# Query tiles as products of rounded halves, and a shorter list of ranked sums, in a PEER step kernel

## The diff under test

Query tiles 2 to 15 of each layer go through the same split as the tiles of u (`split_tile`); tiles 0 and 1 stay in full precision. `x_hi` and `x_lo` are made in two parts. VectorE emits three lower halves before the first head, paces all the others from head 0 on, by 2000 columns while they are query tiles. The list of sums has 112 places (4 x 16 and 12 x 4) instead of 256; a place is taken apart by more arithmetic (`ranks`). The one-hot buffers lie over `S`. Groups are 16 sets and 17 tiles, so that gates begin at hidden tile 60; choices are turned after 55 tiles, exponentials made at tile 38.

```diff
+LONG = 4
+NCAND = LONG * TOPK + (TOPK - LONG) * LONG
-GROUP_S, GROUP_U = 8, 9
+GROUP_S, GROUP_U = 16, 17
+WHOLE_Q = 2
+SPLIT_Q = 16 - WHOLE_Q
+PACE_Q = 2000
-TURN_AT = 51
-EXP_AT = 28
+TURN_AT = 55
+EXP_AT = 38
...
+def lowers_before(layer):
+    return (SPLIT_Q + 2 * P) * layer + SPLIT_Q
...
-        cand = A(2 * 256, 2, 256)
-        cand2 = A(2 * 256, 2, 256)
-        eqs = [A(PH * 256, PH, 256) for _ in range(2)]
+        cand = A(2 * NCAND, 2, NCAND)
+        cand2 = A(2 * NCAND, 2, NCAND)
+        eqs = [S_flat[:, k * PH * 256:(k + 1) * PH * 256].rearrange("p (h n) -> p h n", h=PH) for k in range(2)]
...
                 for g in range(16 + 1):
-                    if g < 16:
+                    if g < WHOLE_Q:
...
+                    elif g < 16:
+                        if g == WHOLE_Q:
+                            pe.wait_ge(xlo_ready, layer + 1)
+                        split_tile(layer, g - 16, g % 2)
...
+            def split_tile(layer, n, b):
+
+
+                take(b)
+                pe.wait_ge(lo_ready, lowers_before(layer) + n + 1)
+                wt = (upper_of(n), lower_of(TILES[f"peer{layer}"] + n))
+                for c in range(DC):
+                    for k, (i, j) in enumerate(PASSES):
+                        last = mm(ps[:, b, 0:T], wt[i][:, c * P:(c + 1) * P], x_half[j][:, c, :],
+                                  c + k == 0, c == DC - 1 and k == 2)
+                last.then_inc(tile_used, 1)
...
+            def candidates(out, first, second, rows):
+
+
+                split, short = LONG * TOPK, TOPK - LONG
+                tt(out[:, 0:split].rearrange("p (a b) -> p a b", b=TOPK),
+                   first[:, 0:LONG].unsqueeze(2).broadcast_to([rows, LONG, TOPK]),
+                   second.unsqueeze(1).broadcast_to([rows, LONG, TOPK]), ALU.add)
+                return tt(out[:, split:NCAND].rearrange("p (a b) -> p a b", b=LONG),
+                          first[:, LONG:TOPK].unsqueeze(2).broadcast_to([rows, short, LONG]),
+                          second[:, 0:LONG].unsqueeze(1).broadcast_to([rows, short, LONG]), ALU.add)
+
+            def ranks(ab):
+
+
+                a, b, at = ab[:, 0], ab[:, 1], ab[:, 2]
+                own(v.scalar_tensor_tensor(a, b, float(LONG - TOPK), a, ALU.add, ALU.max))
+                own(v.tensor_scalar(b, a, float(LONG), float(LONG * (TOPK - LONG)), ALU.mult, ALU.add))
+                own(v.scalar_tensor_tensor(b, a, float(TOPK), b, ALU.mult, ALU.min))
+                own(tt(b, at, b, ALU.subtract))
...
-                pace(2 * 400)
+                pace(2 * (NCAND + 280))
...
+                    v.tensor_copy(abf[:, i, 2, :], pos)
                     v.tensor_scalar(abu[:, i, 0, :], pos, 4, None, ALU.logical_shift_right)
-                    own(v.tensor_scalar(abu[:, i, 1, :], pos, 15, None, ALU.bitwise_and))
-                    own(v.tensor_copy(abf[:, i], abu[:, i]))
-                    pace(1200)
+                    own(v.tensor_scalar(abu[:, i, 1, :], pos, 2, None, ALU.logical_shift_right))
+                    own(v.tensor_copy(abf[:, i, 0:2], abu[:, i, 0:2]))
+                    ranks(abf[:, i])
+                    pace(2400)
...
-                w.next(xhi_ready)
-                tt(x_lo[:, :], xnbuf, x_hi[:, :].bitcast(F32), ALU.subtract).then_inc(xlo_ready, 1)
-                v.tensor_copy(keys8, C("iota").unsqueeze(2).broadcast_to([P, P, OHT]))
+                for i in range(2):
+                    part = slice(i * DC * T // 2, (i + 1) * DC * T // 2)
+                    w.next(xhi_ready)
+                    last = tt(x_lo[:, part], xnbuf[:, part], x_hi[:, part].bitcast(F32), ALU.subtract)
+                last.then_inc(xlo_ready, 1)
...
+                    step = PACE_Q if split[0] < 0 else PACE
+                    while work[0] >= step:
+                        work[0] -= step
+                        next_lower()
+
+                for _ in range(WHI):
+                    next_lower()
+                v.tensor_copy(keys8, C("iota").unsqueeze(2).broadcast_to([P, P, OHT]))
                 for h in range(PH):
+                    assert split[0] + 16 > min(2 * h + 2, 15)
                     w.next(s_copied, 2)
-                    if h == 5:
-                        pace(WHI * PACE)
-                    choose_head(h, pace if h >= 5 else no_pace)
+                    choose_head(h, pace)
...
+                upper(-SPLIT_Q)
                 for g in range(17):
...
-                    if 16 - WHI <= g < 16:
-                        upper(g - (16 - WHI))
+                    if g == 0:
+                        for e in range(1, WHI):
+                            upper(e - SPLIT_Q)
+                    if WHOLE_Q <= g < 16:
+                        upper(g - 16 + WHI)
```

More of the change, by code:

```diff
@@ L940, in choices @@
                 last.then_inc(for_dve, 1)
+            def split_tile(layer, n, b):
[7 more added lines that the diff above has]
+                last.then_inc(tile_used, 1)
             def experts(layer):
                 u0 = TILES[f"peer{layer}"]
-                lo0, s0, h0 = 2 * P * layer, NSETS * layer, P * layer
+                lo0, s0, h0 = lowers_before(layer), NSETS * layer, P * layer
                 parts = lambda e: (upper_of(e), lower_of(u0 + e))
-                pe.wait_ge(xlo_ready, layer + 1)
                 marks[layer] = list(taken)
                 def hidden(n):
[L952 to L960, removed]
+                    split_tile(layer, n, n % 4)
                 def gate_set(i):
@@ L1714, in choose_head @@
                        for i in range(2) for k in range(2)], pace)
[L1715 removed]
                 for i in range(2):
[L1717 to L1719 removed]
+                    last = candidates(cand[:, i], v16[:, i, 2 * h], v16[:, i, 2 * h + 1], P)
                 own(last)
[L1721 removed]
+                pace(2 * (NCAND + 280))
                 top16([(ts16[:, i, h], posu[:, i, h], cand[:, i], cand2[:, i]) for i in range(2)], pace)
@@ L1726, in choose_samples @@
                 top16([(v16s[:, k], i16su[:, k], Ss[:, k], Ss2[:, k]) for k in range(2)], pace)
-                shape = [SR, TOPK, TOPK]
-                own(tt(cands.rearrange("p (a b) -> p a b", a=TOPK), v16s[:, 0].unsqueeze(2).broadcast_to(shape),
-                       v16s[:, 1].unsqueeze(1).broadcast_to(shape), ALU.add))
+                own(candidates(cands, v16s[:, 0], v16s[:, 1], SR))
                 pace(400)
@@ L1746, in gates @@
                 tt(ts16s, ts16s, smaxs.broadcast_to([SR, TOPK]), ALU.subtract).then_inc(gate_in, 1)
+                v.tensor_copy(abfs[:, 2], posus)
                 v.tensor_scalar(abus[:, 0], posus, 4, None, ALU.logical_shift_right)
-                own(v.tensor_scalar(abus[:, 1], posus, 15, None, ALU.bitwise_and))
-                own(v.tensor_copy(abfs, abus))
-                pace(600)
+                own(v.tensor_scalar(abus[:, 1], posus, 2, None, ALU.logical_shift_right))
+                own(v.tensor_copy(abfs[:, 0:2], abus[:, 0:2]))
+                ranks(abfs)
+                pace(1200)
                 def one_hot(i, k):
@@ L1805, in peer @@
                 row_norm(f"norm_ffn{layer}")
-                w.next(xhi_ready)
-                tt(x_lo[:, :], xnbuf, x_hi[:, :].bitcast(F32), ALU.subtract).then_inc(xlo_ready, 1)
-                v.tensor_copy(keys8, C("iota").unsqueeze(2).broadcast_to([P, P, OHT]))
+                for i in range(2):
[3 more added lines that the diff above has]
+                last.then_inc(xlo_ready, 1)
                 u0 = TILES[f"peer{layer}"]
-                lo0, s0, h0, p0 = 2 * P * layer, NSETS * layer, P * layer, (P - LEAD_U) * layer
+                lo0, s0, h0, p0 = lowers_before(layer), NSETS * layer, P * layer, (P - LEAD_U) * layer
                 hid, sets, done = marks[layer], marks["sets", layer], marks["done", layer]
-                split, work = [0], [0]
+                split, work = [-SPLIT_Q], [0]
                 def lower(e, it=0):
@@ L1819, in lower, with next_lower @@
                        ALU.subtract).then_inc(lo_ready, 1)
-                def no_pace(cols):
-                    pass
+                def next_lower():
+                    if split[0] < TURN_AT + WHI:
+                        lower(split[0])
+                        split[0] += 1
                 def pace(cols):
                     work[0] += cols
[L1827 to L1831, removed]
+                    step = PACE_Q if split[0] < 0 else PACE
[5 more added lines that the diff above has]
+                v.tensor_copy(keys8, C("iota").unsqueeze(2).broadcast_to([P, P, OHT]))
                 for h in range(PH):
+                    assert split[0] + 16 > min(2 * h + 2, 15)
                     w.next(s_copied, 2)
-                    if h == 5:
-                        pace(WHI * PACE)
-                    choose_head(h, pace if h >= 5 else no_pace)
+                    choose_head(h, pace)
                 w.next(s_copied)
@@ L2456, in peer @@
```

(6 more changed lines are left out.)

17 lines of the change are left out of this document (9 added, 8 removed).

## What the kernel has to compute

```
q = (xb @ w_q)                              # 16 groups of 128: 8 heads x 2 halves
s = einsum(q, sub_keys)                     # 128 scores for each group
s1, i1 = top_k(s[:, :, 0], 16); s2, i2 = top_k(s[:, :, 1], 16)
cand = s1[..., :, None] + s2[..., None, :]  # 256 sums
top_s, top_pos = top_k(cand, 16)            # 16 experts of 16384 for each head
gate = softmax(top_s)
act = gelu(u_tab[experts] . xb)
out = sum(gate * act * v_tab[experts])
```

## Where the time went without the edit

| | us |
|---|---|
| median of 3 runs | 2641.36 |
| lowest, highest | 2639.98, 2645.32 |
| span of the profiled execution, first to last instruction | 2637.8 |
| query stage of layer 0, in the trace | 351.23 to 416.52 |
| hidden tiles of layer 0 and their gates | 416.52 to about 828 |
| tiles of v of layer 0 | to about 1190 |
| the same three in layer 1 | 1783.67, about 1849, about 2262, about 2625 |

### Profiler output for the unedited kernel

The page is one execution under the profiler, slowest core; times in us unless marked ns, Lnnn a source line. Parts: engine busy times, 40 slices in busy tenths (PEclk is TensorE's granted clock), DMA queues, the critical chain, the costliest instruction groups (busy, mean ns, idle before and its releaser), DMA issues.

```text
span 2637.8 us, 54662 instructions
## 1 busy us (share of the span) xinstructions
PE 2579.1 (98%) x19336; PEld 2280.9 (86%) x19336; DVE 1788.1 (68%) x3581; ACT 1311.9 (50%) x2640; POOL 257.2 (10%) x359
## 2 busy tenths in 40 slices
PE   8988899999999999999999999999999999999998
PEld 6777689999998887877799999978999999888786
DVE  4735569968897555553677777738996889655554
ACT  1344224457776444443455555522446777544443
POOL 0035100000000100000013333310000000100000
PEclk9999999999999999999999999999999999999999
DMA  5321044554445656557013333323555444565653
GB/s 174 119 72 36 16 144 161 178 174 153 160 153 176 223 188 213 188 183 252 21 30 92 92 92 90 93 93 124 172 175 166 160 153 160 194 208 188 215 190 121
DMA packets 112868, 382.08 MB, mean 145 GB/s; under 512 B 17465, under 2 KB 21818, under 8 KB 112130
## 3 DMA queue, kind: packets, MB, share of 16 engines
q1 hardware_dynamic: 94706, 324.40, 37.1%
q0 software_dynamic: 17936, 54.67, 6.8%
HBM read 373.94 MB, written 5.06 MB: 144 GB/s over the span
## 4 chain that ended last, share of the span: by engine, by line
PE 91%; DVE 5%; issue 1%; ACT 1%; DMA 0%; DVEq 0%; POOL 0%; SPq 0%; ACTq 0%; POOLq 0%
PE ps L827 90%; DVE arena L1632 2%; DVE ring_lo L1632 1%; ACT arena L2430 1%; DVE arena L1636 1%; DVE arena L1761 1%; PE ps L1171 0%; PE ps L893 0%; PE ps L1176 0%; ACT L2430 0%; DVE arena L1647 0%; DMA cst<-in_consts 0%; DVE xbuf L1632 0%; ACT w_hi L2430 0%; DVE arena L1650 0%
## 5 line engine op out<-in xcount | busy, mean ns | idle before, releaser
L1632 DVE TENSOR_TENSOR ring_lo<-ring,w_hi 128x1024 fp32r<-128x1024 f32 x512 | 625.8, 1225 | 413.8 <-ACT w_hi L2430 409.0
L2430 ACT ACTIVATE arena<-ps 128x256 f32<-128x256 f32 (+24 forms) x995 | 411.1, 431 | 750.4 <-PE ps L827 689.0
L2430 ACT ACTIVATE w_hi<-ring 128x1024 fp32r<-128x1024 f32 x512 | 542.4, 1059 | 364.3 <-PE ps L827 353.8
L827 PE MATMUL ps<-x_hi,w_hi 128*128 128x264 f32 x2048 | 592.0, 289 | 2.9 <-DVE ring_lo L1632 2.9
L827 PE MATMUL ps<-x_hi,ring_lo 128*128 128x264 f32 x2048 | 581.7, 284 | 0.0
L827 PE MATMUL ps<-x_lo,w_hi 128*128 128x264 f32 x2048 | 581.7, 284 | 0.0
L827 PE MATMUL ps<-w_hi,h_lo 128*128 128x512 f32 x1024 | 406.5, 397 | 0.0
L827 PE MATMUL ps<-w_hi,h_hi 128*128 128x512 f32 x1024 | 403.8, 394 | 1.1 <-issue 1.1
L827 PE MATMUL ps<-ring_lo,h_hi 128*128 128x512 f32 x1024 | 401.0, 392 | 0.0
L827 PEld LDWEIGHTS ps<-x_hi,w_hi 128*128 128x128 f32 x2048 | 386.3, 189 | 4.3 <-issue 4.3
L827 PEld LDWEIGHTS ps<-x_lo,w_hi 128*128 128x128 f32 x2048 | 386.2, 189 | 0.0
(11 more groups left out here) (176 smaller groups left out, 2551.7 us busy)
## 6 DMA issues: line engine op xcount, KB each, us to landing
ring<-in_wstream SPq DMA_DIRECT2D x608, 512.0 KB, 3.3
arena<-in_cache_t POOLq DMA_DIRECT2D x128, 128.0 KB, 2.3
arena<-in_cache_n POOLq DMA_DIRECT2D x128, 128.0 KB, 2.3
arena<-in_mla_w POOLq DMA_DIRECT2D x1, 3072.0 KB, 10.3
arena<-in_state POOLq DMA_DIRECT2D x4, 512.0 KB, 4.0
out_wkv_s<-arena POOLq DMA_DIRECT2D x4, 512.0 KB, 4.6
arena<-in_cache_t SPq DMA_DIRECT2D x128, 16.0 KB, 1.8
arena<-in_consts SPq DMA_DIRECT2D x1, 1536.0 KB
```

The lines of the kernel that those rows point to most:

```text
L827: return nc.tensor.matmul(out, lhsT, rhs, start=start, stop=stop, **kw)
L1632: return v.tensor_tensor(out, a, b, op)
L2430: return nc.scalar.activation(out, in_, func, **kw)
```

## Measured

Faster: a run takes 0.59% less time than it did.

The changed kernel takes 2627.93 us (median of 4 runs, 2623.17 to 2629.99), the kernel before 2641.43: ratio 0.9941, 95% interval 0.9928 to 0.9954. Run again, beside the kernel before and with the experiments, it took 2628.6 against 2639.48, ratio 0.9959 (0.9947 to 0.9971): 10.9 us less, where the first timing has 13.5.

A forecast was written before the change was run, and what follows sets the result against it. TensorE was taken as the bound, with VectorE right behind in one stretch. Each layer -7.6 + 1.2 = -6.4 us, two layers -12.8, so 2628.6 us on the median; range 2623 to 2635, with rivals C and A 2620 to 2639.

The forecast's parts named there:

- TensorE's part: Query stage: a split tile's period falls from 4.01 to 3.47 us, 7.6 us saved a layer over 14 tiles, bounds 6.0 to 9.1.
- the argument from rows 6: Query stage: earlier profile has the first short product behind exact ones 0.23 us ahead of the next, not 0.12; 0.11 added.
- 121 or 112.5 ns: Time of one short product on TensorE: 121 ns by the measured rows, 112.5 by the skill's rule; the forecast used 121.
- Rival C: Query stage: short product takes 0.111 us, no extra for the switch; 11.3 us won a layer, 2618.8 us; chance 0.07.
- VectorE's part: VectorE, per layer: 16.1 us of lower halves and 3.6 of gates added, heads save 12; 7.7 us more, still keeping up.
- Rivals A and B: VectorE starves TensorE over the heads: A, head stays 10.2 us, 2638.8, chance 0.11; B, head 10.6, 2646.2, chance 0.06.
- The added stall: Samples and gates: TensorE waits longer for VectorE, 1.2 us more a layer, between 0 and 3.
- Turn, gates, start: Choices ready at 554, 15 us before the turn; gate stage nothing in sum; x_lo ends about 2 us earlier.
- D: Gate stage falls to VectorE if its turn grows past 3.45 us; about no gain; chance 0.03.
- The margin of the exponentials: ScalarE makes the exponentials after tile 38, VectorE wants them at lower half 42; about 4 tiles (11 us) to spare.

The follow-up runs named there:

- pace2600: The changed kernel with a lower half of a query tile each 2600 columns instead of 2000; 2641.37 us, ratio 1.0008 to the kernel before.
- narrow_only: The kernel before with only the list of 112 sums and its arithmetic on places, query tiles whole; 2640.83 us, ratio 1.0007.
- wide: The changed kernel with the old list of 256 sums, all else of the change kept; 2618.54 us, ratio 0.9921 to the kernel before.
- one_part: The changed kernel with x_hi and x_lo made in one piece each; 2631.40 us, ratio 0.9959 to the kernel before.

## Looking back

### Why the prediction was right, step by step

**Sign and size.** Forecast 2628.6, measured 2627.93. The mechanism is as forecast: TensorE's time for the query tiles, less some of it lost again behind the choices. That the number is so near is in part luck. Of the stages alone I had -12.8 us and the traces show -13.9, by two terms that were off and partly cancel: 3.0 us more won in the query stages, 1.8 more lost behind them. And the difference of the medians was 13.5 us once and 10.9 the other time.

**TensorE's part, mis-sized.** I took 3.47 us for the new period, with 0.11 for the switch after exact products. It is 3.36. The first short product is there with 0.09 more to the next, but it starts 0.09 sooner behind the scores (0.36 for 0.45, whether exact or short products lie ahead of them). Nothing is added: 0.65 x 14 = 9.1 in a layer, the bound I had given, and 9.06 measured. I had counted the distance on one side of the first short product alone. What the argument from rows 6 lacked was the distance on its other side.

**121 or 112.5 ns.** The short products kept to 24 in 2.91 us. The Trainium skill (TensorE: Matmul & The Clock Gate, Back-to-back issue gap) gives its formula, 112.5 ns by my estimate, for a single product apart, and says that in a stream the weight loads count too; these 24 have a weight load each in the trace, so that the formula was not the one for them. Rival C falls with the 121 ns.

**VectorE's part.** The head came out at 8.56 for my 8.7, the four sums at 0.63 for 0.75. Rivals A and B fall: FIND_INDEX8 on 112 columns takes 270 ns for 419. The estimate of 0.86 for four sums from the Trainium skill (VectorE: DVE Perf Modes, The TRN2 errata) is near their lengths, which are 220 and 202 ns on average, 0.84 for the four; but here they overlap and take 0.63.

**The added stall.** Forecast 1.2 us in a layer, between 0 and 3; the stretch behind the query stage is 1.35 longer in layer 0 (817.91 - 405.19 against 827.89 - 416.52) and 2.9 in layer 1. Its place was right, the 4.2 us behind the last lower half that comes before the end of the choices. What I hadn't is the clock: 1.5 us in layer 1.

**Turn, gates, start.** Choices forecast at 554, in the trace at 550; not a limit, as said. The gate stage has no wait, D falls. The first lower half comes 2 us earlier for the tokens' two parts, as counted, and that is worth 0.96 us of TensorE by the run that takes it away. The margin of the exponentials, which I put at four tiles or 11 us, is half of that: ScalarE begins its table load for them at 517.59 and VectorE comes to them at 523.33, 5.7 us later. My count was right, 42 lower halves of hidden tiles were out by then, but VectorE is ahead of TensorE by about two tiles there, and I hadn't taken that off. pace2600 uses the rest up.

**What I didn't see.** The lower halves keep up with either list, since the counter grows with the columns. I had the short list as a condition for the gain. It isn't one, as long as the turn is at 55. With it the choices end some six tiles ahead of the turn, where TensorE still wants lower halves, and the stages are 2.8 us (layer 0) and 4.4 (layer 1) longer than with the wide list, whose choices end at the turn.

### What to carry to other kernels

When an engine is fed by another through work put in between by hand, ask of each stretch without such work where the fed engine stands when it comes, not how much time there is in all. A saving on the engine beside the bound was worth nothing by itself (narrow_only); here its only use was to allow an earlier turn, and by the earlier end of the choices it cost 2.8 and 4.4 us a layer against wide. Compare the stages in two traces, not only medians, when other stages scatter by more than what is sought.

### What the runs showed of the hardware

The clock of TensorE fell to half for some 3 us after it had stood for 2.0 us in layer 1 (0.50 in the stretch 1977.4 to 1980.4); that cost 1.5 us more than the wait itself. The fall began over a microsecond after the products had started again, so that it doesn't stand in the wait's own rows. With a stand of 3.8 us the clock fell in both layers, before the products started again. After stands of 2.0 us it also stayed at 1.00 (layer 0 of the same traces, both layers of one_part), so that the length of the stand alone doesn't decide.

Four exact products of 128 columns take 0.36 us to the start of the next product where that is a short one, and 0.45 where it is an exact one; the short one is then 0.09 further from its successor than others are, and nothing is added in sum. Four additions of VectorE of 64 and 48 columns last 0.84 us added up and take 0.63.
